# Casting the feed-forward matrices in the projection stage instead of the attention stage

**Profiler page.** One profiled execution on the slowest core, in us unless ns is written; L12 is line 12 of the kernel. 1 busy time (PEld: TensorE's weight loads), 2 busy tenths in 40 slices (PEclk: granted clock), 3 DMA queues, 4 the chain that ended last, 5 costly groups with the idle time before them and its releaser, 6 DMA issues.

```text
span 2941.1 us, 41996 instructions; the slowest of 8 cores (2915.4 to 2941.1 us)
## 1 busy us (share of the span) xinstructions
PE 2343.4 (80%) x13210; PEld 1279.1 (43%) x13404; DVE 1653.3 (56%) x3058; ACT 1076.2 (37%) x1598; POOL 493.7 (17%) x604
## 2 busy tenths in 40 slices
PE   6964899876875997948832169999998999999996
PEld 6962444433443554523412034444444444444443
DVE  4962666565663674737886346463636463636332
ACT  2004555545653775735731123232222222222210
POOL 1900112130223120026830100010101010000000
PEclk9999999988987796979976579999999999999998
DMA  5598456696663997176103965262625253535140
GB/s 135 156 271 195 115 140 157 157 207 236 240 229 96 143 152 207 31 182 188 44 15 104 198 142 142 63 196 65 195 63 189 70 182 76 179 80 172 44 165 29
DMA packets 218276, 415.48 MB, mean 141 GB/s; under 512 B 79952, under 2 KB 104944, under 8 KB 214096
## 3 DMA queue, kind: packets, MB, share of 16 engines
q1 hardware_dynamic: 109744, 255.78, 29.4%
q0 software_dynamic: 86944, 140.69, 22.3%
q10 hardware_dynamic: 21376, 16.32, 1.9%
HBM read 354.31 MB, written 94.27 MB: 153 GB/s over the span
## 4 chain that ended last, share of the span: by engine, by line
PE 54%; DVE 16%; DMA 13%; issue 8%; POOL 3%; ACT 2%; SPq 2%; ACTq 1%; DVEq 1%; POOLq 0%
PE ps_h L1781 18%; PE ps_mm L1805 10%; PE pj_ps L680 9%; DMA xt<-xoth 3%; DMA xt<-xext 3%; PE ps_acc L1024 2%; PE ps_mm L1758 2%; PE ps_mm L1756 2%; PE pj_ps L677 2%; PE ps_s L1007 2%; DMA w<-w3b 1%; DMA w1b<-w 1%; PE ps_ss L1743 1%; PE tp_ps L650 1%; PE ps_ss L1735 1%
## 5 line engine op out<-in xcount | busy, mean ns | idle before, releaser
L1781 PE MATMUL ps_h<-h2T,w 128*128 128x512 bf16 x2752 | 636.1, 386 | 20.8 <-DVE actT L2049 7.5
L680 PE MATMUL pj_ps<-hT,win_b 128*128 128x512 bf16 x1613 | 403.2, 393 | 52.3 <-DVE hT L786 29.8
L1781 PEld LDWEIGHTS ps_h<-h2T,w 128*128 128x128 bf16 x2816 | 278.4, 100 | 355.5 <-issue 51.4
L1805 PE MATMUL ps_mm<-actT,w_b 128*128 128x512 bf16 x1381 | 303.8, 379 | 1.4
L1875 ACT ACTIVATE silu<-ps_h 128x512 f32<-128x512 f32 x176 | 103.5, 592 | 430.6 <-PE ps_h L1781 430.6
L680 PEld LDWEIGHTS pj_ps<-hT,win_b 128*128 128x128 bf16 x1664 | 159.9, 101 | 225.1 <-issue 74.4
L2049 DVE TENSOR_TENSOR actT<-ps_h,silu 128x512 bf16<-128x512 f32 x176 | 120.8, 689 | 216.9 <-PE ps_h L1781 201.6
L710 ACT ACTIVATE sqj<-xt 128x1024 bf16<-128x1024 f32 x144 | 151.1, 1049 | 234.6 <-ACTq L136 150.1
L1040 ACT ACTIVATE pT<-ps_s 128x1024 bf16<-128x1024 f32 x192 | 194.6, 1023 | 93.1 <-PE ps_s L1007 87.4
L1805 PEld LDWEIGHTS ps_mm<-actT,w_b 128*128 128x128 bf16 x1408 | 137.9, 98 | 166.0
L721 ACT ACTIVATE hT<-tp_ps,modc,sc 128x512 bf16<-128x512 bf16 x192 | 148.7, 777 | 136.2 <-PE tp_ps L650 135.6
(11 more groups left out here) (235 smaller groups left out, 3425.7 us busy)
## 6 DMA issues: line engine op xcount, KB each, us to landing
xt<-xoth SPq DMA_DIRECT2D x24, 2048.0 KB, 9.7
w<-w1b SPq DMA_DIRECT2D x176, 256.0 KB, 3.0
w<-w3b SPq DMA_DIRECT2D x176, 256.0 KB, 3.3
wada<-w_ada SPq DMA_DIRECT2D x16, 1536.0 KB, 8.1
xt<-xext SPq DMA_DIRECT2D x12, 2048.0 KB, 18.2
Us<-ud POOLq DMA_DIRECT2D x128, 128.0 KB, 7.8
Uc<-Us SPq DMA_DIRECT2D x64, 256.0 KB, 4.0
xT<-xTown POOLq DMA_DIRECT2D x8, 2048.0 KB, 11.7
```

What stands on the lines that cost most here:

```text
L680: i = e.matmul(out=pj_ps[n % 4][:], lhsT=win_b[:, kc, col0:col0 + 128], rhs=hT[b][:, kc, :], start=(kc == 0), stop=(kc == 7))
L1781: i = e.matmul(out=h_ps[n % 4][:], lhsT=w13[k % 3][:, wi, kc, :], rhs=h2T[:, kc, :], start=(kc == 0), stop=(kc == 7))
L1805: i = e.matmul(out=bank[:], lhsT=w2_b[:, j, dc * 128:(dc + 1) * 128], rhs=actT[:, j, :], start=(j == 0), stop=(j == NFC - 1))
```

**Starting point.**

| what | value |
| --- | --- |
| time, median of 3 runs | 2944.37 us (2943.28 to 2999.02) |
| the profiled execution's own time | 2942.87 us |
| its span on the slowest core | 2941.1 us (cores: 2915.4 to 2941.1) |
| busy TensorE matmul (PE) | 2343.4 us, 80% |
| busy VectorE (DVE) | 1653.3 us, 56% |
| busy ScalarE (ACT) | 1076.2 us, 37% |
| busy GpSimd (POOL) | 493.7 us, 17% |
| HBM read, written | 354.31 MB, 94.27 MB |
| share of the chain of waits | PE 54%, DVE 16%, DMA 13%, issue 8% |

**Task.**

```python
h   = rmsnorm(x) * (1 + scale1) + shift1
q, k, v, u = split(h @ w_in)                      # 1024 -> 4 x 512
attn = dilated_attention(rope(q), rope(k), v)     # 8 heads of 64, three dilations
ssm  = s5_bidirectional(u)                        # state space model, then a gate
x   = x + gate1 * (concat(rmsnorm(attn), rmsnorm(ssm)) @ w_o)
h   = rmsnorm(x) * (1 + scale2) + shift2
x   = x + gate2 * ((silu(h @ w1) * (h @ w3)) @ w2)   # w1, w3: 1024 x 2816
y   = rmsnorm(x)
```

**Change tried.** The casts leave `pool_b`, where they stood before the value load of the third head pair, and go into `pool_a`: up to four behind the k and v stores of each tile that is own or halo (tiles 0 to 10). The wait on `s_wffn` comes before every eighth cast instead of every eleventh.

```diff
@@ pool_a
                         e.dma_start(out=v_s.ap()[hc, ti * TA:(ti + 1) * TA, :].rearrange("(st p) n -> p st n", p=128),
                                     in_=v_o[b][:, :, hc * 130:(hc + 1) * 130]).then_inc(s_vst[b], 16)
                     n_kv[b] += 16
+
+                    for n in range(4 * ti, min(4 * ti + 4, 2 * NFC)):
+                        if n and n % 8 == 0:
+                            e.wait_ge(s_wffn, 16 * n)
+                        wsrc, wdst = ((w1, w1b), (w3, w3b))[n // NFC]
+                        e.dma_start(out=wdst.ap()[n % NFC], in_=wsrc.ap()[:, n % NFC * 128:(n % NFC + 1) * 128].rearrange(
+                            "(kc p) f -> p kc f", p=128)).then_inc(s_wffn, 16)
                 if is_own[ti]:
@@ pool_b
             e.dma_start(out=mD[:], in_=consts.ap()[:, 1280:1344]).then_inc(s_mD, 16)
             for p in range(1, 4):
-                if p == 2:
-                    n = 0
-                    for wsrc, wdst in ((w1, w1b), (w3, w3b)):
-                        for j in range(NFC):
-                            if n and n % 11 == 0:
-                                e.wait_ge(s_wffn, 16 * n)
-                            e.dma_start(out=wdst.ap()[j], in_=wsrc.ap()[:, j * 128:(j + 1) * 128].rearrange(
-                                "(kc p) f -> p kc f", p=128)).then_inc(s_wffn, 16)
-                            n += 1
                 if p >= 2:
                     e.wait_ge(s_pvB, NG * (p - 1))
                 v_load(e, p)
```

**Outcome.** Run time went up by 1.5%.

| | before | after |
| --- | --- | --- |
| median time, us | 2947.19 (4 runs, 2943.28 to 2999.02) | 2992.88 (4 runs, 2987.61 to 3001.81) |
| ratio of the runs, 95% interval | | 1.0146 [1.0128, 1.0165] |
| span of the profiled execution, slowest core, us | 2941.1 (core 0) | 2987.2 (core 3) |

The account below looks back on a forecast made before the run. It took attention to be bound by a value load behind GpSimd's casts, the projection stage by TensorE in its middle and loads at both ends. 20 us gained, 26 given back: no change that counts, 2950 us, range 2922 to 2982.

Parts of the forecast that it names:

- Attention gains about 20 us: Attention: without casts ahead of it, the third head pair's value load starts early, ending TensorE's 17.3 us wait; about 20 gained.
- The low granted clock behind that wait: Attention, behind TensorE's 17.3 us wait for the value load: the granted clock is low there, perhaps 3 us more gained.
- Startup loses about 12 us: Start of the projection stage: eight casts, 28 us of transfers, fall beside x loads on the chain; sharing costs perhaps 12.
- The middle tiles have room: Projection stage, middle tiles: DMA busy 0.60, about 33 us per tile leaves some 13 free, about what four casts want.
- The end loses 14 us: Projection stage, 537 to 660 us: the last eight slots' casts, 28 us, land with stores of U; perhaps 14 show.
- The strongest way to slower: Projection stage: no room, some 5 us late for eight tiles, both ends pay 28 us; about 3020 us; over 2% slower: 0.05.

**Why the prediction was wrong.**

The main cause: beside the casts, the loads and stores of the projection stage take longer than their readers can wait. In the middle tiles an x load landed in 16.5 us before and in 25.2 after (core 3, medians), and ScalarE wants it some 21 us after its issue; so tiles that went at the pace of TensorE came to wait for a load, and at the end of the stage the wait for the last value stores grew from 21.8 to 51.8 us. From the third x load to the first key load (medians of the cores) the stage took 416 us before and 485 after, 1.6 us per cast. With two casts per tile instead of four the stage lost about 30 us, 1.4 per cast (an estimate from the time, which was some 6 us longer, and the 24 us that attention gained). With x loads issued earlier, on one chip, it took 406 without casts, 475 with 36 and 494 with all 44, 2.0 us per cast. Attention gave back only 24 us.

- *Attention gains about 20 us, since a value load no longer stands behind the casts.* Right. The stage took 302.1 us instead of 325.7, and TensorE's wait of 17.3 us for that load is gone. The low granted clock behind that wait, put at 3 us, was worth more: on core 3 it was 0.62 from 1121 to 1160 us before, with TensorE busy all 39 us for 274 matmuls, and 0.96 from 1160 to 1200 us after, with 316 matmuls in 39 us, which makes about 5 us (an estimate). It is the late part of the casts that cost all this: with half of them left in attention the stage took 301.7 us.
- *Startup loses about 12 us, as eight casts share with x loads that set the pace.* Right, though the size was a guess: 12.6 us in the median of the cores, 22 on core 3, where the x loads of tiles 4 and 5 took 27.5 and 27.9 us (21.3 and 20.2 before, on core 0).
- *The middle tiles have room: DMA engines busy 0.60 of the time leave 13 us in a tile of 33, what four casts want.* This is the step that failed, 0 against 27.6 us for six tiles (33.5 to 38.1 us each). An idle share says nothing of when the idle time comes: an x load is issued in the middle of a tile, behind cos and sin loads that wait for a buffer, and ScalarE wants it some 21 us later; 16 to 18 us of transfer fitted, 25 beside the casts do not. Two casts per tile are enough for that (24.4 us, tiles 36.5, on another chip). Nor would a load issued in time have been enough: with x loads issued earlier ScalarE waited no more, but the DMA engines were busy in every slice of the window and the tiles still took 37.6 us, 32.1 without casts, as VectorE waited 34.7 us for stores that landed after 47 us instead of 10. Whether the engines were full there, or the stores only stood behind the casts in their queue, no run tells apart.
- *The end loses 14 us of the 28 that the last eight casts take.* Undersized: 28.3 us. The prediction saw the stores of U, and not that the sync queue holds its key load, and the x loads behind it, until the last value stores have landed; the wait for them was 51.8 us instead of 21.8. With those eight casts moved back to attention the time was 1.007 of the kernel before instead of 1.0146, and with x loads issued earlier, on one chip, that step took 20 us off the end of the stage.
- *The strongest way to slower: x late by 5 us in each middle tile, both ends paying in full, 3020 us.* This is what happened but for its size: 4.6 us in each of six tiles, the end in full, startup not. The range, up to 2982 us, left no room for it.

With the measured terms (startup, middle, end, attention) the sum would have been 2944 + 12.6 + 27.6 + 28.3 - 23.6 = 2989 us; 2992.9 was measured.

The two queues do not shield each other: casts issued from GpSimd lengthened x loads issued from the sync engine, 16.5 to 25.2 us on core 3. The Trainium skill, "DMA: Bandwidth & Descriptors", section "Issuing engines are not separate DMA queues", says that DMAs of all issuers run on the same 16 engines and interleave; the trace agrees.

What stays open: which part of the path the casts and x loads share when pieces are long, engines or memory, since longer pieces lowered the casting queue's share of the engines from 73% to 47% and left x loads at 24.2 us. Early x loads together with two casts per tile, or with long pieces, were not tried, nor an order in GpSimd's queue that lets the stores go ahead of the casts.

**What to carry to other kernels.**

An average DMA share of 0.6 is not a free place of 0.4: look up when a load is issued, when its reader is ready, and how much longer it may take; here half of the casts used up that slack already. Work that is moved from a stage where only its tail is exposed should be moved only by that tail: half the casts moved brought attention all of its 24 us, with the time at 1.002 of the kernel before instead of 1.0146. When a wait is taken away and the time stays, look for the next wait that ends at the same resource; here x was in time and the stores were late instead.

**What was not expected of the hardware.**

- A cast from memory to memory of 512 KB read and 256 KB written takes about 4.6 us of the DMA engines' busy time beside other traffic: an estimate from the tile with early x loads on core 3, 37.7 us fully busy, less the other traffic's 0.58 of 33.1 us, over four. In attention, one after another, 44 took 158 us, 3.6 each.
- The busy share of the DMA engines says little of what they move: with early x loads they were busy in every slice with casts and idle for a third of each tile without, at 152 and 146 GB/s.
- Casts in pieces of 4 KB instead of 512 B lowered their queue's share of the engines from 73.4% to 47.4%, and the time not at all (1.0152 of the kernel before against 1.0146).
- The kernel before took 2943 to 2950 us on one chip and 2964 to 2997 on two others. With x loads ahead of the cos and sin loads it took 2941 and 2948 on one of the latter, 1.1% less than the kernel before there.
